# Channels as rows in every product of a hybrid decoder layer, with weight blocks stored contiguously

### Which function is being tuned?

```
xn   = rmsnorm(x, g_pre);  hcat = xn @ w_in              # 4096 -> 22528: u v za q f i zb ga gb
vn   = layernorm(gelu(v))
y_a  = gelu(u) * chunk_spatial_gate(vn, w_s, b_s) * silu(za)   # chunks of 128 rows, 16 groups
lf   = log(lb + (1-lb) sigmoid(f)); k = (1-lb) sigmoid(-f); q = silu(q)
o, S = hgrn2(q, lf, k, i, S0)                            # 16 heads of 128, chunks of 64 rows
y_b  = rmsnorm_per_head(o) * g_onorm * silu(zb)
merged = sigmoid(ga) * (y_a @ w_pa) + sigmoid(gb) * (y_b @ w_pb)
y    = x + rmsnorm(merged @ w_o, g_post)
```

### What was edited?

Every product now has channels as rows: v, i and w_o too go through one helper, `group`, with 64 products of 260 columns per 128 channels (32 halves of w_pa, w_pb; 256 columns in the prefix). i and v are turned into token rows on TensorE in bf16. The host stores x and y by channels and cuts the weights into blocks whose 32 KB (16 KB for w_pa, w_pb) per partition are contiguous; the cast in the transfer and the three buffers stay. x needs no transposes. Its norm is made of squares, sums and one product with ones, in steps beside an earlier stage (x1 beside prefix 0, x2 beside prefix 1, x3 beside O of pass 0), each x being loaded twice. Pass 0's w_o rows go to HBM and are finished beside V of pass 1. In the prefix the state is one product over 512 rows in place of a chain over 8 chunks. The samples' broadcast of i goes through HBM. GpSimd only issues weight transfers.

```diff
+def x_steps(b):
+
+    if b < 8:
+        return [("square", 2 * b), ("square", 2 * b + 1)]
+    if b == 8:
+        return [("norm", 0)]
+    return [("write", s) for s in range(3 * (b - 9), min(NX, 3 * (b - 8)))]
...
+    wx_d = din("wx", [NWX, 128, 2 * KC * 128])
+    wp_d = din("wp", [32, 128, 2 * H * 128])
+    wo_d = din("wo", [16, 128, 2 * KC * 128])
...
+    z_d = nc.dram_tensor("zraw", [128, KC * NT], F32).ap()
...
+        def group(ring, key, W, c, src, kcn, width, by="act_ev", chunk_key=None):
...
+            hw = width // 2
             for kc in range(kcn):
+                if chunk_key is not None:
+                    pe.wait_ge(S["x_ok"], at("x_ok", (chunk_key, kc // 2)))
                 for hf in range(2):
-                    mm = pe.matmul(ps[:, b + hf, 0:HW], W[:, kc, c0:c0 + 128], src[:, kc, hf * HW:(hf + 1) * HW],
-                                   start=kc == 0, stop=kc == kcn - 1)
+                    mm = pe.matmul(ps[:, b + hf, 0:hw], W[:, (c * kcn + kc) * 128:(c * kcn + kc + 1) * 128],
+                                   src[:, kc, hf * hw:(hf + 1) * hw], start=kc == 0, stop=kc == kcn - 1)
             mm.then_inc(S["proj"], up("proj", key))
 
-        def tm_matmul(ntm, key, src, col0, rows, W, c0, width):
-            b = tm_bank(ntm, key)
-            for kc in range(KC):
-                mm = pe.matmul(ps[0:rows, b, 0:width], src[:, kc, col0:col0 + rows], W[:, kc, c0:c0 + width],
-                               start=kc == 0, stop=kc == KC - 1)
-            mm.then_inc(S["proj"], up("proj", key))
...
+        def row_transposes(n):
+            T = set_of(n)
+            pe.wait_ge(S["act_ev"], at("act_ev", ("I", n)))
+            if n > 0:
+                pe.wait_ge(S["stt"], at("stt", (n - 1, "end")))
             for j in range(NB):
-                tm_matmul(4, ("I", n, j), xT, j * 128, 128, W, c0, 128)
-            if samples:
-                tm_matmul(4, ("I", n, NB), xT, NP, NS, W, c0, 128)
+                tr = pe.transpose(ps[:, BK_D1, j * 64:(j + 1) * 64].bitcast(BF16)[:, 0:128],
+                                  T.i_fm[:, j * 128:(j + 1) * 128], identb[:])
+            tr.then_inc(S["it"], up("it", n))
...
-
-            pe.wait_ge(S["x_ev"], at("x_ev", ("X", p, NB - 1, KC // 4 - 1)))
-            proj(0)
-            gate(0)
+                group(2, ("I", i), WS[i % NWS], 1, XT[p], KC, NP)
+
+            if p > 0:
+                pe.wait_ge(S["x_ok"], at("x_ok", (p, NX - 1)))
+            else:
+                x_norm(0)
+            forget(0)
+            value(0)
             for h in range(H):
                 n = PREFIX_BLK(p, h)
                 if h + 1 < H:
-                    proj(h + 1)
+                    forget(h + 1)
+                row_transposes(n)
                 kdec_transposes(n)
+                if h == 8:
+                    x_norm(p + 1)
                 if h + 1 < H:
-                    gate(h + 1)
-                state_matmuls(n)
-                if p == 0:
-                    pe.wait_ge(S["wm_in"], at("wm_in", h))
-                    if h > 0:
-                        pe.wait_ge(S["wm_ok"], at("wm_ok", h - 1))
-                    pe.transpose(ps[:, BK_ATT, 0:128], wsld[:], identf[:]).then_inc(S["wm_tr"], up("wm_tr", h))
+                    value(h + 1)
+                T = set_of(n)
+                pe.wait_ge(S["ktm"], at("ktm", n))
+                pe.wait_ge(S["itm"], at("itm", n))
+                for j in range(NB):
+                    mm = pe.matmul(ps[:, BK_D0, 256:384], T.kdec_tm[:, j, :], T.i_tm[:, j, :], start=j == 0, stop=j == NB - 1)
+                mm.then_inc(S["stm"], up("stm", n))
...
+            for blk in range(8):
                 W = wait_weights(V_BLK(p, blk))
-                for j in range(NB + 1):
-                    rows = 128 if j < NB else NS
-                    tm_matmul(4, ("V", p, blk, j), xT, j * 128, rows, W, 0, 256)
+                for c in range(2):
...
+        def x_write(xi, s):
+            w = XW[xi]
+            if xi > 0:
+                dve.wait_ge(S["x_in%d" % (s % 2)], at("x_in%d" % (s % 2), (xi, "write", s)))
+            dve.wait_ge(S["x_rs"], at("x_rs", xi))
+            for i in range(2):
+                kc = 2 * s + i
+                src = xres[:, kc, :] if xi == 0 else xst[s % 2][:, i * w:(i + 1) * w]
+                last = dve.scalar_tensor_tensor(out=XT[xi][:, kc, :], in0=src, scalar=pack[:, P_GPRE + kc:P_GPRE + kc + 1],
+                                                in1=rx[:, 0:w], op0=ALU.mult, op1=ALU.mult)
+            last.then_inc(S["x_ok"], up("x_ok", (xi, s)))
...
+        def finish(p, f):
+            q = f % 2
+            dve.wait_ge(S["fz%d" % q], at("fz%d" % q, (p, f)))
+            if f == 0:
+                dve.wait_ge(S["ors"], at("ors", p))
+            dve.tensor_tensor(out=fz[q][:, :, :], in0=fz[q][:, :, :],
+                              in1=rpost[:, :].unsqueeze(1).broadcast_to([128, 2, NT]), op=ALU.mult).then_inc(
+                S["fm1"], up("fm1", (p, f)))
+            dve.wait_ge(S["fm1"], at("fm1", (p, f)))
+            dve.wait_ge(S["fx%d" % q], at("fx%d" % q, (p, f)))
+            dve.tensor_tensor(out=fz[q][:, :, :], in0=fz[q][:, :, :], in1=fx[q][:, :, :], op=ALU.add).then_inc(
+                S["fm2"], up("fm2", (p, f)))
+
...
+        for i, (src, kcn, last) in enumerate(blocks):
+            by = "ws_in%d" % (i % NWS)
+            if i >= NWS:
+                pool.wait_ge(S["proj"], at("proj", blocks[i - NWS][2]))
+            pool.dma_start(out=WS[i % NWS][:, 0:2 * kcn * 128], in_=src).then_inc(S[by], up(by, i, 16))
 
...
+def _blocks(W, starts):
+    k = W.shape[0] // 128
+    out = np.empty((len(starts), 128, 2, k, 128), np.float32)
+    for i, cols in enumerate(starts):
+        for c in range(2):
+            out[i, :, c] = W[:, cols[c]:cols[c] + 128].reshape(k, 128, 128).transpose(1, 0, 2)
+    return out.reshape(len(starts), 128, 2 * k * 128)
```

More of the change, by code:

```diff
@@ L155, in sb @@
         return es.enter_context(nc.sbuf_tensor(name, list(shape), dt))
[L157 to L165, removed]
+    XB = KC * NT * 2
+    SET_B = 8 * NT * 4 + 4 * NP * 2 + 2 * NB * 128 * 2 + NP * 2 + 32 + 128 * 4 + NS * 128 * 4 + NCH * 128 * 2 + 128 * 4
+    H2_B = 36864
+    R = sb("R", [128, 3 * XB // 4], F32)
+    H2 = sb("H2", [128, H2_B // 4], F32)
+    WS = [sb("WS%d" % i, [128, 2 * KC * 128], BF16) for i in range(NWS)]
     Sf = sb("Sf", [128, H, 128], F32)
@@ L213, in build_program @@
[L213 to L221, removed]
@@ new lines, in build_program @@
+    G = view(R, RC, [128, H, NT], F32)
+    merged = view(R, RC, [128, KC, NT], BF16)
+    zres = view(R, RA, [128, KC, NT], F32)
+    xst = [view(H2, i * 2 * NT * 4, [128, 2 * NT], F32) for i in range(2)]
+    xsq = view(H2, 4 * NT * 4, [128, 2 * NT], F32)
+    xac = view(H2, 6 * NT * 4, [128, 2 * NT], F32)
+    rx = view(H2, 8 * NT * 4, [128, NT], F32)
+    osqt = [view(H2, (9 + i) * NT * 4, [128, NT], F32) for i in range(2)]
+    oac = view(H2, 11 * NT * 4, [128, NT], F32)
+    zst = [view(H2, (12 + 2 * i) * NT * 4, [128, 2, NT], F32) for i in range(2)]
@@ new lines, in build_program @@
+    xend = [view(H2, i * 2 * NT * 4, [128, 2 * NT], F32) for i in range(4)]
+    fz = [view(H2, i * 2 * NT * 4, [128, 2, NT], F32) for i in range(2)]
+    fx = [view(H2, (4 + 2 * i) * NT * 4, [128, 2, NT], F32) for i in range(2)]
+    vnb = [view(H2, i * NP * 2, [128, NP], BF16) for i in range(2)]
+    vtm_s = [view(H2, 2048 + i * NP * 2, [128, NB, 128], BF16) for i in range(2)]
+    vsqt = [view(H2, (8 + i) * NT * 4, [128, NT], F32) for i in range(2)]
+    ac1 = view(H2, 10 * NT * 4, [128, NT], F32)
@@ new lines, in build_program, with __init__ @@
+    ac2 = view(H2, 11 * NT * 4, [128, NT], F32)
+    mu_b = view(H2, 12 * NT * 4, [128, NT], F32)
+    bsb = view(H2, 13 * NT * 4, [128, H, 128], F32)
+    tmp = [view(R, RB + XB // 2 + i * NT * 4, [128, NT], F32) for i in range(2)]
+    AA = [view(R, RB + XB // 2 + (2 + i) * NT * 4, [128, NT], F32) for i in range(6)]
+    MM = [view(H2, i * NT * 4, [128, NT], F32) for i in range(4)]
+    class PrefixSet:
+        def __init__(self, o):
+            self.A = []
+            for i in range(5):
+                self.A.append(view(R, o + i * NP * 4, [128, NP], F32))
+            o += 5 * NP * 4
+            self.kdec = view(R, o, [128, NP], BF16)
+            self.i_fm = view(R, o + NP * 2, [128, NP], BF16)
+            self.kdec_tm = view(R, o + 2 * NP * 2, [128, NB, 128], BF16)
+            self.i_tm = view(R, o + 3 * NP * 2, [128, NB, 128], BF16)
@@ new lines, in prefix_phase, with transposes, mixing @@
+                for j in range(NB):
+                    mm = pe.matmul(ps[:, BK_D0, 256:384], T.kdec_tm[:, j, :], T.i_tm[:, j, :], start=j == 0, stop=j == NB - 1)
+                mm.then_inc(S["stm"], up("stm", n))
+        def a_phase(p):
+            xi = NPASS + p
+            pe.wait_ge(S["x_ok"], at("x_ok", (xi, NX - 1)))
```

(159 more changed lines are left out.)

1426 lines of the change are left out of this document (712 added, 714 removed).

### What does the profiler show before the change?

One profiled execution on the slowest core, in us unless ns is written; L12 is line 12 of the kernel. 1 busy time (PEld: TensorE's weight loads), 2 busy tenths in 40 slices (PEclk: granted clock), 3 DMA queues, 4 the chain that ended last, 5 costly groups with the idle time before them and its releaser, 6 DMA issues.

```text
span 5979.7 us, 103355 instructions; the slowest of 8 cores (5766.7 to 5979.7 us)
## 1 busy us (share of the span) xinstructions
PE 4719.4 (79%) x44656; PEld 4063.4 (68%) x44656; DVE 1032.7 (17%) x1978; ACT 1234.2 (21%) x2493; POOL 772.8 (13%) x508
## 2 busy tenths in 40 slices
PE   2776777798878888889888448887899989898792
PEld 2665666677777777677767347677788777777672
DVE  1233221211222220000000121112222200010003
ACT  1332232112343330000011111113344300000110
POOL 1112111211111111111100012111111111111000
PEclk9987898899888889999999779998899899999896
DMA  8998997799999999999999858999999999999993
GB/s 104 99 99 118 95 96 145 88 128 110 112 107 112 109 105 120 119 121 129 124 125 95 139 142 102 121 116 105 107 126 122 118 127 129 127 130 124 117 113 113
DMA packets 1620807, 693.03 MB, mean 116 GB/s; under 512 B 809440, under 2 KB 1600224, under 8 KB 1617128
## 3 DMA queue, kind: packets, MB, share of 16 engines
q0 software_dynamic: 1513728, 570.45, 97.3%
q1 hardware_dynamic: 106632, 115.97, 7.0%
HBM read 1220.76 MB, written 36.04 MB: 210 GB/s over the span
## 4 chain that ended last, share of the span: by engine, by line
PE 39%; DMA 26%; issue 20%; DVE 5%; POOL 4%; ACT 4%; SPq 1%; another core or an unknown queue 0%; DVEq 0%; ACTq 0%; POOLq 0%
PE ps L304 24%; DMA WS<-w_in 18%; PE ps L311 13%; DMA WS<-w_o 4%; POOL WS L1081 3%; DMA R<-xp 2%; SPq L1149 1%; DVE R L892 1%; DVE Sf L892 1%; PE ps L324 1%; POOL R L1133 1%; DVE R L1045 1%; DMA R<-xpre 1%; ACT L589 1%; ACT L594 1%
## 5 line engine op out<-in xcount | busy, mean ns | idle before, releaser
L304 PE MATMUL ps<-R,WS 128*128 128x260 bf16 x24576 | 2920.7, 282 | 333.7 <-DMA WS<-w_in 308.1
L304 PEld LDWEIGHTS ps<-R,WS 128*128 128x128 bf16 x24576 | 2443.7, 100 | 794.1 <-issue 360.2
L311 PE MATMUL ps<-WS,R 128*128 128x128 bf16 (+3 forms) x16896 | 1459.6, 252 | 243.2 <-DMA WS<-w_in 103.5
L311 PEld LDWEIGHTS ps<-WS,R 128*128 128x128 bf16 (+1 forms) x16896 | 1311.8, 100 | 391.2 <-issue 273.2
L1081 POOL DMA_DIRECT2D WS<-w_in x304 | 510.4, 1681 | 3052.3 <-issue 1438.2
L765 ACT ACTIVATE R<-ps 128x520 f32<-128x520 f32 x128 | 77.3, 604 | 1509.2 <-PE ps L304 1509.2
L1019 DVE TENSOR_TENSOR R<-ps,R 128x520 f32<-128x520 f32 x128 | 89.5, 700 | 1472.1 <-PE ps L304 1472.1
L324 PE MATMUL ps<-identf,R 128*128 128x128 f32 (+1 forms) x576 | 86.8, 317 | 318.1 <-POOL R L1113 301.4
L324 PEld LDWEIGHTS ps<-identf,R 128*128 128x128 f32 (+1 forms) x576 | 80.3, 171 | 324.7 <-issue 324.4
L850 DVE TENSOR_TENSOR_SCAN R<-mask,R 128x512 f32<-128x512 bf16 x64 | 78.4, 1224 | 881.7 <-ACT R L594 881.7
L779 ACT ACTIVATE R<-ps 128x256 f32<-128x256 f32 (+1 forms) x160 | 61.1, 382 | 587.1 <-PE ps L311 587.1
(11 more groups left out here) (110 smaller groups left out, 2351.6 us busy)
## 6 DMA issues: line engine op xcount, KB each, us to landing
WS<-w_in POOLq DMA_DIRECT2D x112, 2048.0 KB, 26.4
WS<-w_in POOLq DMA_DIRECT2D x192, 1024.0 KB, 24.5
WS<-w_o POOLq DMA_DIRECT2D x32, 2048.0 KB, 39.8
WS<-w_pa POOLq DMA_DIRECT2D x32, 1024.0 KB, 22.5
WS<-w_pb POOLq DMA_DIRECT2D x32, 1024.0 KB, 19.0
R<-xpre SPq DMA_DIRECT2D x8, 2048.0 KB, 13.9
R<-xp SPq DMA_DIRECT2D x8, 2048.0 KB, 9.2
R<-st SPq DMA_DIRECT2D x32, 512.0 KB, 14.4
```

The lines of the kernel that those rows point to most:

```text
L304: mm = pe.matmul(ps[:, b + hf, 0:HW], W[:, kc, c0:c0 + 128], src[:, kc, hf * HW:(hf + 1) * HW], start=kc == 0, stop=kc == kcn - 1)
L311: mm = pe.matmul(ps[0:rows, b, 0:width], src[:, kc, col0:col0 + rows], W[:, kc, c0:c0 + width], start=kc == 0, stop=kc == KC - 1)
```

### How fast was the old version?

| what | value |
|---|---|
| time, median of 3 (lowest to highest) | 6106.55 us (6026.52 to 6139.02) |
| span of the profiled execution, slowest core | 5979.7 us |
| spans of its 8 cores | 5766.7 to 5979.7 us |
| PE, DVE, ACT, POOL busy | 4719.4, 1032.7, 1234.2, 772.8 us |
| of PE: large products at L304 (fm), at L311 (tm) | 2920.7, 1459.6 us |
| DMA | 693.03 MB written in 1620807 packets, 809440 under 512 B |
| weight queue (q0), share of 16 engines | 97.3% |
| 2048 KB block of w_in or w_o, issue to landing | 26.4 and 39.8 us |

### Faster or slower?

Change in run time: -18.6%.

The changed kernel takes 4946.66 us, median of 4 runs (4935.58 to 5230.83), where the kernel before took 6103.72 us beside it; the ratio is 0.8142 (95% interval 0.8074 to 0.8210). The profiled executions span 4950.5 and 5979.7 us.

The account below looks back on a forecast made before the run. TensorE was taken to bound the kernel, weight transfers close behind. Stages summed to about 4520 us, or 4680 with transfers held at 130 GB/s outside B; with a lower clock at times and timed runs above the profiled span, 4700, range 4480 to 5020.

Parts of the forecast that it names:

- the likeliest case: Whole kernel: the time taken as most likely, 4700 us, between the 4520 us stage sum and the 5020 us upper end.
- The sum by stages: Whole kernel: start 110, prefixes 530, two passes 3824 and last tail 55 us, about 4520 us.
- long contiguous rows: Weight transfers: long contiguous rows should lift the rate, where M reached 128 GB/s with small packets; 145 GB/s is needed.
- The transfer limit: U, M and O need 145 GB/s; held at 130 GB/s outside B, the sum becomes 4680 us.
- Large products: TensorE: 34816 products of 260 columns at 113.5 ns, granted clock 0.99, need about 3920 us.
- the clock below 0.99 that was expected: TensorE's granted clock was 0.86 in B before and is expected below 0.99 at times.
- The prefixes: Before the passes: 32 prefix heads of 128 products at about 16.5 us each, 530 us.
- B: Each pass: 16 heads at 36 us, 29 of large products, the rest scores, states and transposes; 576 us.
- Finishing and x leave the path.: Scaling and transposing x, sample rows and finishing pass 0 leave the path; V takes 118 us, O 235 us.
- u and za: Each pass: products u and za together with the mixing take 255 us.
- The start, 110 us, and the tail, 55 us,: Both ends of the kernel: 110 us until the first x is ready, and 55 us for the last tail.
- The way in which the change could have been slower: Blocks do not overlap: 272 loads of 2 MB at 26.4 us each, about 7190 us; slower by over 2% given 0.02.

### Why the prediction held, and which of its steps did not

The forecast was 4700 us, range 4480 to 5020; measured were 4947 us. Direction and range held, and so did the main mechanism: the waits for weights went, and TensorE (PE) is busy for 86% of the span. The time lay 247 us above the likeliest case, by steps that went wrong in both directions. The sum by stages gave 4520 us and was 430 us short; that the time is in the range owes something to luck, as 160 us were added for a limit of the transfers that did not show.

**Main cause of the outcome.** The packed weight blocks. Put alone into the kernel before they bring it to 0.909 of its time, from a mean of 5849.5 us to 5316.9, and end all waits for weights, 518 us in the profile before. Taken alone out of the changed kernel, its span goes from 4950.5 to 5479.7 us, with 554 us of waits for w_in and w_o back. In stage M (the gates and w_pa, w_pb), where both kernels make the same products, it is plain: 815 and 773 us in the two passes before, 673.1 in each with packed blocks, 765 and 758 in the changed kernel without them. The rest of the change gives the second share, some 370 us with or without packing. With packed weights on both sides PE busy falls from 4585 to 4252 us, of which 195 are the large products, now all with channels as rows, 86 the transposes of x and 78 the product that spread the samples' values.

**What packing does was named wrongly.** The prediction said that long contiguous rows should lift the transfers. With each block packed but read in runs of 1 KB, as long as those before, M still took 673 us. What M needed is that the 4 MB of a block lie together, and not as rows of 1 KB that are 90112 B (w_in) or 16384 B (w_pa, w_pb, w_o) apart. Long runs add less: a block of w_in's columns lands in 15.2 us with them and in 20.0 with packed 1 KB runs, and 124 us of waits for weights outside M are left with the latter. Whether pitch or sheer spread does the harm was not tried. The Trainium skill's "DMA: Bandwidth & Descriptors", section "Latency and other measured facts", has a row on pitches at large powers of two slowing copies, and advises to pad the pitch or lay tiles out contiguously. The advice agrees with M's 673 against 765 us. w_in's pitch is no power of two, and the stages between V and M, which read w_in alone, gained too (1188 against 1044 us in pass 0), so no run here shows the row's mechanism for them; w_o's pitch is one, and its blocks, of the same size and runs, landed in 48.2 us against w_in's 25.3, and packed in 29.4 against 20.0. That is a hint and no test, as w_o is read in another stage. The section "Specifications" of the same page of the Trainium skill puts the smallest transfer for line rate at 512 B. The packed 1 KB runs carried M at 145 GB/s written without a wait; that they run at line rate is not shown, as long runs landed a block sooner.

**The transfer limit was a term too many.** To the 4520 us of the stages, 160 were added in case transfers were held at 130 GB/s. They wrote 146 GB/s in M and nothing waited: the 6144 products of M ran as one piece of 688.67 us, 112.1 ns each. M was also sized too long by itself, at 728 us a pass for these 689: 113.5 ns a product was taken from a stage at a granted clock of 0.99, and each sixteenth of M was put some 2 us above its products, which came to nothing.

**Large products.** They were put at 113.5 ns each, about 3920 us for 34816 (the product is 3952), and took 4059.9 us, 116.6 each. With no stop, in M, one takes 112.1 ns at a clock of 1.00; the mean over the execution was 0.933, and the clock below 0.99 that was expected had no price in the sum by stages.

**The prefixes** (the two passes ahead that make the state). 16.5 us a head was 20.5 (657 us for 32 heads, 127 more than summed). The sum counted PE's work and took x as off the path. But in VectorE's program its share of the next x stood ahead of the state update that PE waits for: 152.8 us of waits, with products at a mean clock of 0.88. With the update put first the prefixes gained only 45 us, as the next head's scan stood behind the same x transfers. With the weight blocks packed in 1 KB runs, where x transfers landed in 9.4 us, they took 553 us, against 630 in a run of the same batch with the long runs.

**B** (16 heads a pass of i, q, f and zb). 36 us a head was 39.6, or 41 from ScalarE's first sigmoid of B to the first gate of M. For i PE needed the pair of PSUM banks that f was in, and ScalarE's sigmoid emptied it only after the norm of the head before: 5.7 us of standing still, then a group of 64 products in 9.48 us in place of 7.32. With the norm's sum issued ahead of f, i took another pair; that gave 52 us over both passes, as 2.9 us of waiting were left there.

**"Finishing and x leave the path."** Scaling x and finishing y were to leave the path; they left it in part. O (w_o) of pass 0 took 345 us and not 235, V of pass 1 205 and not 118. Leaving the x of pass 1 out gave 74 us in O. V stayed as slow, with 62 us of waits until V's banks were emptied and 31 on its sums; by the trace it is held by the finishing of pass 0's rows on VectorE, which no run took out. Over the kernel the idle time of PE hardly moved against the packed kernel before, from 737 to 699 us: the 300 us of waits on x between stages are gone, and nearly as much stands as waits inside stages.

**u and za** with the mixing took 298 and 285 us and not 255. Part of it is 36.2 us of waits on L679, the normalised v, once for each of 32 groups.

By stage the sum closes: 4520 + 127 (prefixes) + 115 (B, 622 and 645 against 2 x 576) + 73 (u, za) + 110 (O) + 87 + 6 (V) - 4 (last O) - 84 (M, 683 and 689 against 2 x 728) = 4950 us, where 4950.5 were profiled. The start, 110 us, and the tail, 55 us, were right. The way in which the change could have been slower, blocks that land one after another (272 x 26.4 us is 7181, not 7190), did not come: blocks overlapped as before.

### What carries over to other kernels?

Before splitting or reordering products for a weight wait, pack each block that one transfer fetches into one region of HBM, and test it alone: here it was a change on the host and gave more (533 and 540 us) than all the rest (some 370). Work moved "beside" a stage is free only if no engine has it, or a wait for its transfer, ahead of something that the busiest engine needs; look at what stands behind it in that engine's program, and count the slower clock after each stop. Sum such stages by the engine whose chain of work, in the order of its program, takes longest, and the rest by TensorE.

### What did the runs show of the hardware?

- The DMA share of a queue says how long packets are in flight, not how near its limit it is. The queue's share was 97.3% with 518 us of waits for weights, and 98.6% with packed 1 KB runs and 124 us of them; with long runs it was 65.2%. Over all queues it was, within M, 1.14 where PE stopped for weights, 1.23 with packed 1 KB runs and 0.8 with long ones, and PE stopped in neither of the last two.
- How soon other queues' transfers land depends on how the weights are read. With 44352 weight packets (12.9 KB each: 571.26 MB / 44352) an x transfer of 520 KB landed in 13.0 us, and in 12.2 to 13.5 in three other runs; with 1119552 packets on the same weight bytes it took 9.4 us. The number of packets alone does not explain it: unpacked, with 1514304 packets, it took 11.7 us, and the rows of w_o's product read back from HBM landed in 5.5 us beside long packets and in 8.8 beside packed short ones. Which property of the packets does it was not tried.
- After a stop of 5.67 us a group of 64 products took 9.48 us, after 2.87 us it took 8.97, and without a stop 7.32. The granted clock, as a share of the upper level of 2.4 GHz, was 0.88 over the prefixes, with short stops in each head, and 1.00 in M without any. By the Trainium skill's "TensorE: Matmul & The Clock Gate", part 1, the array's default state is throttled and activity releases it. The rows of these stages agree; at the start of the kernel the profile has 1.00 over 124 us of which PE was busy for 30, so a throttled state as the default is not shown here.
